# A streaming encoder step on eight cores: squares summed on GpSimd, sample attention by cache, norms and loads moved

## The chip, the cores and the metric

The kernel runs on all eight NeuronCores of one Trainium2 chip. Each core is given its own half of one prompt (2048 of 4096 tokens) and four of the 32 samples (128 tokens), and no core speaks to another. The metric is the device time of the slowest core in microseconds. A core has TensorE (matmuls, into PSUM), VectorE, ScalarE, GpSimd and SyncE; here GpSimd issues the weight transfers and SyncE those of x, y and small tensors. PSUM has eight banks of 128 x 512 float32, called pb0 to pb7.

## The reference, cut to what matters

```python
def rms_norm(x, g):
    return x * rsqrt(mean(x * x, -1) + EPS) * g

def attention_mixer(h, ...):                 # 16 query heads, 4 key/value heads of 64
    q, k, v = split(h @ w_qkv);  q = rms_norm(q, q_g);  k = rms_norm(k, k_g)
    # prompt: a chunk of 64 reads itself and the two before; sample: its 128 cached rows and itself
    s = q @ k.T / 8 - slope[head] * |t - s|
    o = exp(s) @ v / (sum(exp(s)) + exp(sink))
    return o @ w_o

def gmlp_mixer(h, ...):                      # half = 3072, spatial chunks of 128
    u, v = split(gelu(h @ w_uv));  v = rms_norm(v, v_g)
    return (u * (tril(w_s) @ v + b_s)) @ w_out

def trunk(x, p, ...):                        # layer 0: attention, layer 1: gMLP
    for i in range(2):
        h = h + mixer_i(rms_norm(h, g_mix[i]))
        h = h + square(relu(rms_norm(h, g_ffn[i]) @ w1[i])) @ w2[i]
        h = h + sigmoid(rms_norm(h, g_ple[i]) @ w_gate[i]) * (p[i] @ w_proj[i])
```

Outputs are y of prompt and sample, the last 128 key and value rows, the rolled caches of the samples, and the normalised v rows of the sample.

## The kernel before, in words

Activations lie transposed: hT holds 8 chunks of 128 features by up to 1152 tokens in float32, nT the normalised bfloat16 copy. A core works through its tokens in two halves ("stages", st 0 and 1) of 1024, the second with the 128 sample tokens. Tokens are taken in groups: gi 0 and 1 of 512, in the second half also gi 2 of 128 (the sample); in the first half a halo "h" of 128 tokens before the core's own serves only for keys and values. A row `128x512` is so work on a large group, `128x128` on the sample or halo.

Each half goes through both layers: norm n0 and the q, k, v projections; attention by tiles of 128 tokens and key/value heads; W_o (`wo`); MLP (`w1`, `w2`); the gate (`pg`); the gMLP (`vv`, `uu`, `sp`, `wx`); a second MLP and gate. The order is one Python list, ORDER, of small steps, and each engine runs its part of every step in the order of that list; semaphores alone join them. So a step that waits holds up everything behind it on its engine. Lists are interleaved by `merged`, which weighs given costs.

A norm takes: `sq`, ScalarE squares a chunk of hT into one of three buffers sq (line 933); `nm`, TensorE multiplies it with a matrix of 1/1024, adding over the eight chunks in one bank (line 734); `rs`, ScalarE makes the reciprocal root by Ln and Exp (989, 991); `ap`, VectorE applies it to eight chunks (1094). For fn0 and fn1, the norms of the MLPs, `cp` copies h times the gain to nT at once (980) and the root is multiplied in at the eviction of w2 (1168); these need no `ap`. pn0 and pn1 are the gates' norms, gn the gMLP's. Heads are normed likewise by `hb`: square, one matmul (756), Ln, Exp, apply.

In attention, `sc` puts the distances by a matmul with the identity (777) and the keys' products (785) into bank 4 or 5, ScalarE takes the exponential (1024), `pv` multiplies with values (799), `tr` transposes. For the sample, `ss` does this five times per key/value head, once for each of four caches against all 128 queries with the foreign ones masked out, and once for its own keys (811, 815), then `spv` (827).

Weights pass through a ring of six buffers wr. GpSimd requests block i when the last matmul of block i - 6 is done (1266). At the end of the first half SyncE stores y chunk by chunk and, after the eighth, requests x of the second half into hT for this group (1277); a copy xp of the first group's x was requested before, so that its norm runs under the gates. VectorE clears the keys' tile at the head of each half (1082).

## Time and profile before

| what | value |
|---|---|
| runs, us | 2196.75 median, 2194.41 to 2542.53, three runs |
| profiled execution | 2195.28 us |
| its span, slowest core | 2194.2 us (cores 2187.2 to 2194.2) |
| granted TensorE clock, mean | 0.977 |
| TensorE matmul busy | 2017.0 us, 92% |
| VectorE, ScalarE, GpSimd busy | 864.4, 771.7, 78.5 us |
| matmuls | 11984, of which 248 with the ones matrix |

Stages by the first matmul of each, in us: projections 22, scores 78, W_o's end and w1 202, w2 313, gate 427, gMLP 470, wx 659, w1 745, w2 857, gate 970, second half 1011, its scores 1064, sample 1185, w1 1245, w2 1370, gate 1504, gMLP 1566, wx 1777, w1 1884, w2 2009, gate 2144, end 2194. Busy time of TensorE is modelled at the ends, since matmuls overlap; the distance from one start to the next is the better measure of what one costs. A wait in brackets is the idle time before an instruction and who ended it.

### The profile page before, as it was taken

The page shows a single profiled execution, that of the slowest core. Times are in us where ns is not written, and L with a number is a line of the kernel's source. Part 1 is how long each engine was busy: PE and PEld are TensorE (multiplying, and loading weights), DVE is VectorE, ACT ScalarE, POOL GpSimd, SP SyncE. Part 2 cuts the span into 40 slices and gives each one's busy share as a digit, 9 for nine tenths or more (in the row PEclk, how much of TensorE's full clock was granted, in tenths as well). Part 3 has the DMA queues.
Part 4 walks back from the last instruction along what each step waited for, and adds up shares of the span by engine and source line. Part 5 has one row for each costly group of instructions (what it writes and reads, how often), then busy time and mean ns, then how long its engine had stood idle before and what let it go on. Part 6 is the DMA issues. An engine that isn't in the chain of part 4 may idle for free.

```text
span 2194.2 us, 34831 instructions; the slowest of 8 cores (2187.2 to 2194.2 us)
## 1 busy us (share of the span) xinstructions
PE 2017.0 (92%) x11984; PEld 1026.4 (47%) x11984; DVE 864.4 (39%) x1751; ACT 771.7 (35%) x1605; POOL 78.5 (4%) x150
## 2 busy tenths in 40 slices
PE   4888999989999999998777799999899999999998
PEld 1454444446554444443444455444465544555444
DVE  2444331374562243245333244125646631243126
ACT  3665320253322332024665433003534322332013
POOL 0000000000000000001000000000000000000000
PEclk8899999999999999999999999999999999999999
DMA  8622443334334544358130243321454334333312
GB/s 171 120 40 39 77 77 68 63 53 87 69 62 82 93 75 76 61 109 204 35 66 1 39 78 59 68 53 30 80 90 87 59 57 78 66 70 68 59 20 87
DMA packets 39232, 157.97 MB, mean 72 GB/s; under 512 B 6280, under 2 KB 10760, under 8 KB 28552
## 3 DMA queue, kind: packets, MB, share of 16 engines
q0 software_dynamic: 22784, 129.15, 33.2%
q1 hardware_dynamic: 16280, 26.60, 4.0%
q8 instruction: 103, 1.69, 0.3%
q14 instruction: 65, 0.53, 0.1%
HBM read 273.86 MB, written 11.80 MB: 130 GB/s over the span
## 4 chain that ended last, share of the span: by engine, by line
PE 80%; DVE 6%; ACT 6%; issue 5%; DMA 3%; ACTq 0%; DVEq 0%; SPq 0%; POOL 0%; POOLq 0%
PE pb L857 21%; PE pb L867 20%; PE pb L921 8%; PE pb L899 7%; PE pb L891 7%; PE pb L883 4%; PE pb L848 3%; PE pb L748 2%; ACT sq L933 2%; DVE nT L1094 2%; PE pb L734 2%; DMA hT<-xT 2%; PE pb L777 1%; PE pb L785 1%; PE pb L910 1%
## 5 line engine op out<-in xcount | busy, mean ns | idle before, releaser
L867 PE MATMUL pb<-arena,wr 128*128 128x512 bf16 (+1 forms) x2560 | 481.7, 347 | 0.0
L857 PE MATMUL pb<-nT,wr 128*128 128x512 bf16 (+1 forms) x2560 | 471.5, 347 | 0.2
L867 PEld LDWEIGHTS pb<-arena,wr 128*128 128x128 bf16 x2560 | 228.8, 98 | 242.4 <-issue 0.8
L857 PEld LDWEIGHTS pb<-nT,wr 128*128 128x128 bf16 x2560 | 229.1, 98 | 241.7 <-issue 0.7
L1159 DVE TENSOR_TENSOR arena<-ad 128x512 bf16<-128x512 f32 x320 | 190.3, 612 | 290.3 <-ACT ad L1031 290.3
L933 ACT ACTIVATE sq<-hT 128x512 bf16<-128x512 f32 (+1 forms) x232 | 128.1, 556 | 460.8 <-DVE hT L1170 429.4
L1031 ACT ACTIVATE ad<-pb 128x512 f32<-128x512 f32 x320 | 163.7, 532 | 304.1 <-PE pb L857 301.4
L899 PE MATMUL pb<-nT,wr 128*128 128x512 bf16 (+1 forms) x960 | 194.9, 351 | 6.2 <-ACT arena L1057 6.2
L1168 DVE TENSOR_TENSOR tp<-pb,rstd 128x512 f32<-128x512 f32 (+1 forms) x80 | 48.9, 612 | 362.7 <-PE pb L867 362.3
L921 PE MATMUL pb<-arena,wr 128*128 128x512 bf16 (+1 forms) x960 | 183.7, 349 | 2.1 <-DVE tp L1216 2.1
L891 PE MATMUL pb<-wr,nT 128*128 128x384 bf16 x1088 | 180.2, 328 | 3.9 <-DVE nT L1094 3.8
L734 PE MATMUL pb<-sq,ones_d 128*128 128x512 bf16 (+1 forms) x248 | 87.1, 355 | 68.4 <-ACT sq L933 67.5
L883 PE MATMUL pb<-nT,wr 128*128 128x512 bf16 (+1 forms) x640 | 136.1, 357 | 10.4 <-DVE ad L1178 10.2
L891 PEld LDWEIGHTS pb<-wr,nT 128*128 128x128 bf16 x1088 | 106.8, 98 | 76.4 <-issue 7.8
L1146 DVE TENSOR_TENSOR hT<-pb,hT 128x512 f32<-128x512 f32 (+1 forms) x80 | 48.9, 612 | 223.5 <-PE pb L921 158.8
L921 PEld LDWEIGHTS pb<-arena,wr 128*128 128x128 bf16 x960 | 86.2, 98 | 94.4 <-issue 5.1
L980 ACT ACTIVATE nT<-hT,cn_t 128x512 bf16<-128x512 f32 (+1 forms) x80 | 52.5, 656 | 202.9 <-DVE hT L1146 202.9
L899 PEld LDWEIGHTS pb<-nT,wr 128*128 128x128 bf16 x960 | 84.0, 99 | 78.6 <-issue 9.6
L748 PE MATMUL pb<-nT,wr 128*128 128x512 bf16 (+1 forms) x400 | 101.3, 382 | 13.7 <-DVE nT L1094 11.8
L1188 DVE SCALAR_TENSOR_TENSOR tp<-arena 128x384 bf16<-128x384 bf16 x136 | 75.2, 558 | 87.4 <-ACT arena L1042 87.4
L1057 ACT ACTIVATE arena<-pb 128x512 bf16<-128x512 f32 (+1 forms) x120 | 63.0, 534 | 123.4 <-PE pb L899 118.9
L1024 ACT ACTIVATE arena<-pb 128x256 bf16<-128x256 f32 (+1 forms) x336 | 94.1, 360 | 25.0 <-PE pb L785 19.0
(113 smaller groups left out, 1580.5 us busy)
## 6 DMA issues: line engine op xcount, KB each, us to landing
wr<-w POOLq DMA_DIRECT2D x64, 1024.0 KB, 9.0
wr<-w_v POOLq DMA_DIRECT2D x16, 768.0 KB, 9.0
wr<-w_u POOLq DMA_DIRECT2D x16, 768.0 KB, 7.5
wr<-w_x POOLq DMA_DIRECT2D x16, 768.0 KB, 7.5
hT<-xT SPq DMA_DIRECT2D x32, 256.0 KB, 7.7
wr<-w_g POOLq DMA_DIRECT2D x8, 1024.0 KB, 8.8
...
```

The lines of the kernel that those rows point to most:

```text
L734: pe.matmul(pb[b][:, 0:n], ones_d[:], sqr[(i - 1) % 3][:, 0:n], start=(c == 0), stop=(c == 7)).then_inc(stat, 1)
L748: ins = pe.matmul(out[:, 0:n], w[:, kc, f0:f0 + 128], x, start=(kc == 0), stop=(kc == 7))
L857: ins = pe.matmul(out[:, 0:n], w[:, kc, f % 4 * 128:(f % 4 + 1) * 128], nT[:, kc, t0:t0 + n], start=(kc == 0), stop=(kc == 7))
L867: ins = pe.matmul(out[:, 0:n], w[:, f, :], hid[:, f, t0:t0 + n], start=(f == 0), stop=(f == 31))
L883: ins = pe.matmul(out[:, 0:n], wg[:, kc, dc % 4 * 128:(dc % 4 + 1) * 128], nT[:, kc, t0:t0 + n], start=(kc == 0), stop=(kc == 7))
L891: ins = pe.matmul(out[:, 0:384], nT[:, kc, t * 128:(t + 1) * 128], w[:, kc, :], start=(kc == 0), stop=(kc == 7))
L899: ins = pe.matmul(out[:, 0:n], w[:, kc, j * 128:(j + 1) * 128], nT[:, kc, t0:t0 + n], start=(kc == 0), stop=(kc == 7))
L921: ins = pe.matmul(out[:, 0:n], w[:, f, :], prd[f // 3][:, f % 3, t0:t0 + n], start=(f == 0), stop=(f == 23))
L933: act.activation(sqr[(i - 1) % 3][:, 0:n], src, AF.Square).then_inc(sqs, 1)
L1024: ins = act.activation(Pu[slot][:, half, i * n:(i + 1) * n], pb[b][:, i * n:(i + 1) * n], AF.Exp, scale=float(SLOPES[h]))
L1031: act.activation(r[:, 0:n], pb[b][:, 0:n], AF.Relu).then_inc(ev[b], 1)
L1159: dve.tensor_tensor(hid[:, f, t0:t0 + n], r[:, 0:n], r[:, 0:n], ALU.mult).then_inc(hids, 1)
```

## The change

1. **One matmul with ones per norm** for fn0, fn1, pn0, pn1: ScalarE squares chunk 0 into an accumulator, GpSimd adds the squares of chunks 1 to 7, and TensorE multiplies the sum once. n0, nh and gn keep eight matmuls.
2. **GpSimd squares x** for the halo and for the later groups' n0 (`psq`), in place of ScalarE.
3. **The norm's tail** (matmul, root, eight applications) goes into slots of two applications behind later steps; with three groups, the tails of groups 1 and 2 are both behind gates.
4. **W_o in halves** of four matmuls, in banks 0 and 1, and scores of tiles 4 to 7 and of the sample get bank 2 as a third. The first group's projections rotate over five banks.
5. **The sample**: one score job per head for all caches, where each cache meets its own 32 queries, exponentials written into zeroed blocks pz; eight jobs instead of twenty. Its q and k projections are joined to 512 and 256 columns and moved from tiles 0 to 3 to tiles 4 to 7.
6. **Loads**: x of the second half is requested chunk by chunk, two stores behind; the first weights wait for two chunks of x, not four. GpSimd clears keys and value borders.

```diff
+def by_chunk(ph, gi):
+    return ph in ("gn", "n0", "nh")
+def norm_tail(st, ph, gi, lag=0):
+    out = [[] for _ in range(lag)] + [([] if by_chunk(ph, gi) else [("nm", st, ph, gi)]) + [("rs", st, ph, gi)]]
     if not ph.startswith("fn"):
-        out += [("ap", st, ph, gi, c) for c in range(8)]
+        out += [[("ap", st, ph, gi, c), ("ap", st, ph, gi, c + 1)] for c in range(0, 8, 2)]
     return out
+def pooled_norm(st, ph, gi):
+    out = [[("psq", st, ph, gi, c)] for c in range(2)]
+    out += [[("nm", st, ph, gi, c)] + ([("psq", st, ph, gi, c + 2)] if c < 6 else []) for c in range(8)]
+    return out + norm_tail(st, ph, gi)
...
 def blocks8(kind, st, tag, ph, ng):
...
-        wait = [("nm", st, ph, gi, dc)] + (norm_tail(st, ph, gi) if dc == 7 else [])
-    return out, wait
+        wait = unslot(norm_tail(st, ph, gi)) if dc == 7 and gi == 0 else []
+    return out, [norm_tail(st, ph, gi, gi if ng == 3 else 1) for gi in range(1, ng)]
...
     if st == 0:
-        out += merged((qkv[:10], 32768), (norms[:9], 8192))
-        qkv = qkv[10:] + qkv_bundles(0, "h", 128, halo=True)
-        out += flat(b for pair in zip(qkv, norms[9:], strict=True) for b in pair)
+        out += flat(threaded(qkv_bundles(0, 0, 512), doubled(pooled_norm(0, "nh", "h")), 9))
+        out += flat(qkv_bundles(0, "h", 128, halo=True))
+        rest = [(slot, 1600) for slot in pooled_norm(0, "n0", 1)]
     else:
-        out += flat(qkv[:9])
-        for i in range(6):
-            out += flat(qkv[9 + i:10 + i] + norms[3 * i:3 * i + 3])
+        qkv = threaded(qkv_bundles(st, 0, 512), doubled(pooled_norm(st, "n0", 2)), 0)
+        out += flat(threaded(qkv, pooled_norm(st, "n0", 1), 4))
...
+    if last:
+        wo = qkv_bundles(st, 2, 128) + wo
+    out += merged((attn_bundles(st, range(4, 8)), 58000), (wo, 45000 if last else 33000))
...
         elif k == "sc":
-            take(s, [4, 5])
+            take(s, [4, 5] if s[2] < 4 else [4, 5, 2])
...
# ScalarE
+                if c == 0 and not by_chunk(ph, gi):
...
+                    act.activation(accview(st, ph, gi), hview(s, c), AF.Square).then_inc(sqs, 1)
+                else:
+                    square(s, hview(s, c), n)
# TensorE, sample scores
+                    for b4 in range(4):
+                        lo = t * 128 + 32 * b4
+                        ins = pe.matmul(oq[:, :, b4, :], kcz[:, b4, g * 128:(g + 1) * 128], qT[:, c0:c0 + 4, lo:lo + 32], start=False, stop=(b4 == 3))
# GpSimd
+        after = {("psq", 0, "n0", 1, 7): [3, 4, 5]}
...
+        for s in ORDER:
+            if s[0] == "clear":
...
+                pool.memset(kz, 0.0).then_inc(kvi, 1)
...
+            elif s[0] == "psq":
...
+                pool.tensor_tensor(tph[(i - 1) % 2][:, 0:n], hview(s, c), hview(s, c), ALU.mult).then_inc(psqs, 1)
+            if s[0] == "sq" and s[4] > 0 and not by_chunk(*s[2:4]):
...
+                pool.wait_ge(sqs, SQ[s])
+                if c > 1:
+                    pool.wait_ge(sus, SU["sq", st, ph, gi, c - 1])
+                pool.tensor_tensor(x if c == 7 else accview(st, ph, gi), accview(st, ph, gi), x, ALU.add).then_inc(sus, 1)
...
+            for i in after.pop(job, []):
+                load_block(i)
# SyncE
-                if st == 0 and dc == 7:
-                    for c in range(8):
+                if st == 0 and dc >= 2:
+                    for c in range(dc - 2, dc - 1 if dc < 7 else 8):
                         sp.wait_ge(ys[gi][c], 16)
                         load_x(1, gi, c)
```

What order this gives is seen at three places. On TensorE, the first projections of the program stood so behind the first norm (L734 the matmul with ones, its 128x128 form the halo's; L748 keys and queries, L764 values, L756 the head norms):

```order
L734 MATMUL pb<-sq,ones_d 128x512 x8
L748 MATMUL pb<-nT,wr 128x512 x12
L756 MATMUL pb<-sq,blk 128x512
L748 MATMUL pb<-nT,wr 128x512 x4
L734 MATMUL pb<-sq,ones_d 128x128
L764 MATMUL pb<-wr,nT 128x256 x8
L756 MATMUL pb<-sq,blk 128x512
L734 MATMUL pb<-sq,ones_d 128x128
L764 MATMUL pb<-wr,nT 128x256 x16
L734 MATMUL pb<-sq,ones_d 128x128
```

```order
L885 MATMUL pb<-sq,blk 128x512
L893 MATMUL pb<-wr,nT 128x256 x8
L885 MATMUL pb<-sq,blk 128x512
L893 MATMUL pb<-wr,nT 128x256 x16
L878 MATMUL pb<-nT,wr 128x512 x20
L885 MATMUL pb<-sq,blk 128x512
L878 MATMUL pb<-nT,wr 128x512 x8
L885 MATMUL pb<-sq,blk 128x512
L878 MATMUL pb<-nT,wr 128x512 x8
L885 MATMUL pb<-sq,blk 128x512
L878 MATMUL pb<-nT,wr 128x512 x4
L858 MATMUL pb<-tp,ones_d 128x128 x2
```

The halo's matmuls with ones (now L858, from tile tp) have left the keys, values and first queries, and stand behind the fifth query projection.

On VectorE, from the last part of the last w2 to the gate of the second half (L1168 and L1170 evict w2, L1094 applies a norm, L1178 and L1180 are the gate's):

```order
L1094 SCALAR_TENSOR_TENSOR nT<-hT,cn_t,rstd 128x512 x8
L1168 TENSOR_TENSOR tp<-pb0,rstd 128x512
L1170 TENSOR_TENSOR hT<-tp,hT 128x512
L1168 TENSOR_TENSOR tp<-pb1,rstd 128x128
L1170 TENSOR_TENSOR hT<-tp,hT 128x128
L1094 SCALAR_TENSOR_TENSOR nT<-hT,cn_t,rstd 128x512 x8
L1168 TENSOR_TENSOR tp<-pb2,rstd 128x128
L1170 TENSOR_TENSOR hT<-tp,hT 128x128
L1178 TENSOR_TENSOR ad2<-pb6,ad2 128x512
L1180 TENSOR_TENSOR hT<-hT,ad2 128x512
```

```order
L1328 TENSOR_TENSOR hT<-tp,hT 128x512
L1326 TENSOR_TENSOR tp<-pb7,rstd 128x128
L1328 TENSOR_TENSOR hT<-tp,hT 128x128
L1326 TENSOR_TENSOR tp<-pb0,rstd 128x128
L1328 TENSOR_TENSOR hT<-tp,hT 128x128
L1336 TENSOR_TENSOR ad0<-pb1,ad0 128x512
L1338 TENSOR_TENSOR hT<-hT,ad0 128x512
L1336 TENSOR_TENSOR ad1<-pb6,ad1 128x512
L1338 TENSOR_TENSOR hT<-hT,ad1 128x512
L1336 TENSOR_TENSOR ad2<-pb0,ad2 128x512
L1338 TENSOR_TENSOR hT<-hT,ad2 128x512
L1246 SCALAR_TENSOR_TENSOR nT<-hT,cn_t,rstd 128x512 x2
```

The eight applications of group 1 stood ahead of the last small eviction; now (L1246) the first two of them stand behind the third gate.

On GpSimd, the first weight requests of the program before (L1266) and now (L1421):

```order
L1266 DMA wr<-w_kv 128x4096
L1266 DMA wr<-w_q 128x4096 x2
L1263 DMA bias<-cbias 128x1152
L1266 DMA wr<-w_o 128x4096 x2
L1266 DMA wr<-w 128x4096
L1240 DMA pT<-pTd 128x2x1024
```

```order
L1421 DMA wr<-w_kv 128x4096
L1421 DMA wr<-w_q 128x4096 x2
L1425 DMA bias<-cbias 128x768
L1438 MEMSET arena 128x4608
L1439 MEMSET arena 128x36
L1456 TENSOR_TENSOR tp<-arena 128x128 x8
L1456 TENSOR_TENSOR tp<-hT 128x512 x8
L1421 DMA wr<-w_o 128x4096 x2
L1421 DMA wr<-w 128x4096
L1398 DMA pT<-pTd 128x2x1024
```

The requests for W_o, the first block of w1 and p (L1398) have sixteen squares of x (L1456) and the clearing (L1438, L1439) ahead of them.

## Rows read from the trace of the kernel before

**Rows 1.** The page, part 1: busy us, share of the span, instructions.

```profile
PE 2017.0 (92%) x11984; PEld 1026.4 (47%) x11984; DVE 864.4 (39%) x1751; ACT 771.7 (35%) x1605; POOL 78.5 (4%) x150
```

**Rows 2.** Windows: stretch, length, busy PE PEld DVE ACT POOL, PEclk, DMA share, GB/s.

```profile
0.00:77.90 77.90, 41.05 (x173) 17.30 (x173) 23.64 (x44) 36.79 (x73) 5.22 (x14) 0.89 0.90 173
77.90:134.00 56.10, 49.33 (x442) 29.44 (x443) 27.58 (x71) 38.34 (x99) 1.61 (x3) 0.91 0.43 82
134.00:202.40 68.40, 54.30 (x468) 30.61 (x466) 28.69 (x73) 40.18 (x98) 1.06 (x2) 1.00 0.09 17
...
1010.80:1064.40 53.60, 35.03 (x138) 13.95 (x138) 25.07 (x35) 30.91 (x57) 5.81 (x9) 0.87 0.75 134
1064.40:1132.30 67.90, 55.91 (x541) 36.17 (x541) 29.66 (x88) 47.61 (x133) 1.60 (x3) 0.95 0.29 53
1132.30:1185.00 52.70, 40.83 (x396) 24.90 (x394) 20.14 (x61) 29.11 (x80) 0.00 (x0) 0.94 0.02 5
1185.00:1244.90 59.90, 40.32 (x333) 23.37 (x331) 12.13 (x30) 31.22 (x116) 1.06 (x2) 0.89 0.03 4
1504.30:1566.20 61.90, 50.75 (x264) 24.61 (x264) 40.37 (x75) 34.42 (x60) 0.59 (x2) 0.89 0.14 26
2144.10:2194.20 50.10, 42.29 (x241) 20.70 (x241) 33.49 (x66) 16.50 (x30) 0.00 (x0) 0.97 0.26 95
```

**Rows 3.** The chain of waits, whole span: start us, length us, what.

```profile
28.95 9.96 DMA arena<-xhT
...
202.47 110.63 PE pb L857 x512
...
1019.38 25.68 DMA hT<-xT
```

**Rows 4.** Timeline of TensorE in a w2 stage, second half: start us, length us.

```profile
1410.36 7.07 PE L867 MATMUL pb<-arena,wr 128*128 128x512 bf16 x32
...
1417.48 1.95 PE L867 MATMUL pb<-arena,wr 128*128 128x128 bf16 x32
```

**Rows 5.** Groups by line and shape: count, busy us, mean ns, idle before.

```profile
L734 PE MATMUL pb<-sq,ones_d 128*128 128x512 bf16 x192 | 74.6, 393 | 40.8 <-ACT sq L933 39.9
...
L734 PE MATMUL pb<-sq,ones_d 128*128 128x128 bf16 x56 | 12.5, 224 | 27.7 <-ACT sq L933 27.6
```

**Rows 6.** TensorE waits in w2, wx, w2, second half: us, times, longest.

```profile
PE pb L734 <- ACT sq L933: 4.1, 7, 0.6
...
PE pb L734 <- ACT sq L933: 5.9, 8, 0.8
...
PE pb L734 <- ACT sq L933: 4.4, 7, 0.9
```

**Rows 7.** Groups by line and shape, VectorE and GpSimd.

```profile
L1170 DVE TENSOR_TENSOR hT<-tp,hT 128x512 f32<-128x512 f32 x64 | 44.3, 693 | 6.6
...
L1229 POOL TENSOR_SCALAR_AFFINE_SELECT ad<-ad 128x128 f32<-128x128 f32 x1 | 0.3, 287 | 0.2 <-POOL ad L1227 0.2
```

**Rows 8.** Timeline of VectorE, then TensorE, second half, first gate.

```profile
1503.69 5.39 DVE L1094 SCALAR_TENSOR_TENSOR nT<-hT,cn_t,rstd 128x512 bf16<-128x512 f32 x8 [1.71 <-ACT rstd L991]
...
1512.99 3.57 PE L883 MATMUL pb<-nT,wr 128*128 128x512 bf16 x8 [1.99 <-DVE ad L1178]
```

**Rows 9.** Timeline of TensorE, first projections: start, length, idle before.

```profile
22.07 5.22 PE L748 MATMUL pb<-nT,wr 128*128 128x512 bf16 x12 [7.10 <-DVE nT L1094]
...
39.50 0.27 PE L734 MATMUL pb<-sq,ones_d 128*128 128x128 bf16 x1 [11.13 <-ACT sq L933]
```

**Rows 10.** TensorE's waits from 134.0 to 202.4, and from 1185.0 to 1244.9.

```profile
PE pb L777 <- ACT arena L1024: 9.2, 9, 1.9
...
PE pb L811 <- ACT arena L1024: 7.3, 4, 2.1
```

**Rows 11.** Groups by line and shape, ScalarE: exponentials of prompt and sample.

```profile
L1024 ACT ACTIVATE arena<-pb 128x256 bf16<-128x256 f32 x256 | 79.1, 384 | 19.7 <-PE pb L785 19.0 <-issue 0.2
...
L1024 ACT ACTIVATE arena<-pb 128x128 bf16<-128x128 f32 x80 | 15.0, 283 | 5.3 <-PE pb L815 5.3
```

485 lines of the change are left out of this document (307 added, 178 removed).

## The prediction

> **What bounds the kernel now.** I read the page first: TensorE is busy for 92% of the span, no other engine for 40% [rows 1]. So the time is the sum of TensorE's work and of TensorE's gaps, and the question for every edit is which of the two it shortens. Next the windows by stage. In the long MLP and gMLP stages TensorE has no gap worth naming; seven stretches at the head of each half and at the MLP gates do [rows 2]. Last the timelines and waits inside those stretches.
>
> The unit price is from the chain: 512 matmuls of 512 columns in 110.63 us are 0.216 us each [rows 3]. In a w2 stage a group of 32 begins at 1410.36 and the next at 1417.48, 7.12 us later: 32 x 0.216 = 6.91, and one matmul of squares with ones [rows 4]. A 128-column matmul costs 1.95/32 = 0.06 us [rows 4]. With these two prices, and others by their columns (256 at 0.108, 384 at 0.162, 65 at 0.04), I add up the matmuls that the program places in each stretch. That is "work" below; a stretch's length less its work is "gap" (it holds the half-rate clock too).
>
> Before, in us: 0 to 77.9, first matmul of the projections at 22.07, so 55.8 with 28.7 of work, gap 27. 77.9 to 134.0: 56.1, work 44.2, gap 12. 134.0 to 202.4: 68.4, work 52.4, gap 16. The second half: 1010.8 to 1064.4: 53.6, work 25.1, gap 28.5. 1064.4 to 1132.3: 67.9, work 50.2, gap 18. To 1185.0: 52.7, work 36.8, gap 16. To 1244.9: 59.9, work 32.3, gap 27.6. Together 414 us with 269.7 of work and 144.7 of gap. The lengths are [rows 2].
>
> **The change, part by part.**
>
> *Squares summed ahead of TensorE.* There were 248 matmuls with ones, 192 of 512 columns and 56 of 128 [rows 5]. Those of the norms fn0, fn1, pn0 and pn1 go from eight to one per token group: 16 groups of 512 and 4 of 128, times seven, so 112 x 0.216 + 28 x 0.06 = 25.9 us of work. Of this, two w2 stages and one wx stage in each half are free of other limits: 3 x 14 x 0.216 = **9.1 us** in the first half, 3 x (14 x 0.216 + 7 x 0.06) = **10.3 us** in the second. The remaining 6.5 us are in the W_o part of the stretches above.
>
> In the second half each of these matmuls also waited. With three token groups, a square's matmul stands behind a sample matmul group of only 1.95 us [rows 4], and ScalarE's square is not ready: in the three stages 4.1 + 5.9 + 4.4 = **14.4 us**, up to 0.9 at a time [rows 6]. With one matmul at the end of the chain, these waits go whole. What is late next is the sum itself, priced below.
>
> *What an addition on GpSimd costs.* No row has a two-input elementwise operation on GpSimd. The nearest are its one-input select of 128 elements, 287 ns, 1.15 us if 512 cost four times as much, and VectorE's two-input addition of 512, 0.69 us [rows 7]. Bounds: 0.69 and, at double the one-input price, 2.3 us; I take 1.2, the side of GpSimd's own row. (The Trainium skill, GPSIMD Engine Reference, section 4.1, advises against GpSimd for two-input elementwise work, as about half as fast as VectorE; by that rule and the 4497 ns for 2048 elements of its section 3.1 an addition of 512 is 1.12 us, an estimate, and the choice of engine would cost 4 x 0.43 us at the gates. No run here shows it yet.) In w2 and wx one addition has 5 to 7 us, so 84 of the 112 large ones are covered; were they not, rival 5 applies. On the path lies only the last addition before each matmul with ones where a gate waits for it: four w2-to-gate passages at 1.2, **+5 us** (0.69 gives 3, 2.3 gives 9).
>
> *The gate in the second half.* Before, the eight applications of group 1's norm stood in one run on VectorE (5.39 us from 1503.69), ahead of the last small eviction; behind it came that chunk's square, and TensorE then waited 1.99 us for a gate's bank [rows 8]. The new order puts two applications behind each gate. I take 5 us at each of the two such gates, the most of that run of 5.39 that could hold TensorE up (1.99 of the wait shown, the rest at the last square and in the half-rate clock that follows): **-10 us**. They are 61.9 and 50.1 us long now [rows 2].
>
> *Start of the program.* TensorE begins at 22.07 and stops for 11.13 us at 39.50: the matmul with ones for the halo's squares stands between the projections, and its input lands at 28.95 + 9.96 = 38.9 [rows 3, 9]. Now they stand behind the fifth of eight q projections, and those of the later group's x between the first scores. That removes the wait; weights start after two chunks of x instead of four, 1 us earlier. What stays: the first 12 matmuls run at half rate (5.22 us for 2.6 [rows 9]), and the halo's norm is applied just before its key projection. I take a gap of 6 in place of 27. Squaring x on GpSimd (1.2 us each) paces the scores at 77.9 to 134: gap 8 instead of 12.
>
> *Attention with W_o.* The scores wait for the exponentials of the two score banks: 9.2 us in nine waits between 134.0 and 202.4 [rows 10]. Now three banks and W_o in halves between them. Exponentials take 0.384 us x 2 for each score job [rows 11], 24.6 us for four tiles against 35 of work, so ScalarE can follow. Gap 9 instead of 16 in the first half; in the second 8 instead of 16.
>
> *Head of the second half.* x of group 1 was requested in one burst after all eight stores, and its fifth chunk took 25.68 us from 1019.38 [rows 3]; the matmuls with ones behind it stood in TensorE's order. Now chunk c is requested once chunk c's store has landed, two gates later: the first at about 1005, ahead of W_o's weights. The clearing of keys leaves VectorE (GpSimd has nothing else there), and five banks serve the projections. What is late next: the eight applications of group 1's norm in one run, 6 us, before its projections. Gap 10 instead of 28.5. The following stretch loses the sample's small q and k projections to the next one and keeps gap 11 of 18.
>
> *Sample attention.* Twenty score jobs become eight. 48 of the 80 exponentials of 128 columns go, 48 x 0.283 = 13.6 us of ScalarE [rows 11], and 5.4 us of matmuls (8.9 to 3.5). TensorE waited 7.3 us at its scores [rows 10]; its whole gap is 27.6. Gap 11 instead of 27.6. GpSimd clears the zero blocks long before, under the attention of the prompt.
>
> After, then: work 27.0 + 45.9 + 49.2 + 25.1 + 44.2 + 41.1 + 25.1 = 257.6, which is 12.1 less; gap 6 + 8 + 9 + 10 + 11 + 8 + 11 = 63, which is 81.7 less; start 1 earlier. **Sum of the stretches -94.8.**
>
> **Sum.** -94.8 - 9.1 - 10.3 - 14.4 - 10 + 5 = -133.6. The profiled execution takes 2195.3 us (span 2194.2), 1.5 us below the median of the runs, 2196.75. 2195.3 - 133.6 = **2062 us**. What is certain of this is small: 19.4 of matmuls in covered stages, 12.1 in the stretches and 14.4 of waits, 46 us; the other 88 depend on how well three engines interleave.
>
> **Rivals.**
>
> 1. *The stretches stay bound by the interplay.* Gaps in attention come from loops (score, exponential, bank free) and from engines that take their jobs in order. For it: ScalarE is busy 38.3 of 56.1 us there and TensorE 49.3 [rows 2], both have gaps, neither bounds. If half of the 81.7 is kept: 2062 + 41 = 2103 us. Chance 0.22.
>
> 2. *VectorE and GpSimd hinder each other.* Where both read SBUF at the same time one stops for the other: VectorE's additions of 0.69 us and norm applications would each wait up to 1.2 us. Nothing in the rows shows it, since GpSimd computes nothing now. Price: half of the 16 large squares and 28 large additions in the stretches, 22 x 0.6 = 13, and two at each of four gates, 5: +18, 2080 us. As much if DMA keeps x late: the engines' share is 0.75 over that stretch [rows 2], and x at 1045 again would give back 18 us. Chance 0.12. The Trainium skill, SBUF — State Buffer, section "SBUF: two separate sides", has such a rule: an exclusive lock for the whole instruction when VectorE has two SBUF inputs. By that rule the applications of norms, not the MLP, would pay.
>
> 3. *Deeper.* The gaps fall to 40, since the clock stays up once TensorE is fed: 2062 - 23 = 2039 us. Chance 0.1.
>
> 4. *Less than 2% in all.* Only the certain 46 us, less 5: 2154 us. Chance 0.03.
>
> 5. *GpSimd becomes the chain: slower.* It adds in program order, weight requests stand in the same queue, and ScalarE's squares wait for the addition three back. While an addition takes under 7.1 us, w2 and wx cover it; but the 28 large ones at W_o have about 1.9 us each. At t us the loss is 28 x (t - 1.9) + 84 x (t - 7.1). It eats the gain at t = 6.7 and is 2% slower from t = 7.4: at 7.5, 157 + 34 = 191, so 2253 us. The nearest rows, doubled, are three times below that. Chance 0.03.
>
> **Numbers.** Forecast 2062 us with chance 0.5; the rivals 0.22, 0.12, 0.1, 0.03, 0.03. About 2% (44 us) is what a measurement of this kernel can tell from no change. The range 2030 to 2118 takes in the first three rivals and the bounds 0.69 and 2.3 of the addition (-2 and +4 at the gates, up to 16 more in the stretches), and leaves out a fuller loss of interplay and the last two. Faster needs under 2153: the forecast and rivals 1 to 3, 0.94; same 0.04, rival 4 and the lower end of rival 5; slower 0.02, the rest of it.
>
> **What would show it.** Matmuls with ones: 108, and none waiting in w2 or wx of the second half. GpSimd's 512-element operations near 1.2 us. No wait of TensorE over 2 us between 22 and 50 us. x of group 1 landed by 1030 or its counterpart, about 60 us after the gates begin. First w1 matmul at about 166 us (202.4 now); from the end of the gates to w1 in the second half 175 us (234 now). The sample's stretch near 36 us. If VectorE's two-input operations last longer or start late beside GpSimd's, rival 2 is right; if the stretches end late with ScalarE and TensorE both at 70 to 85%, rival 1.

## The result, and the profile after

The changed kernel takes **2101.09 us** (median of four executions; the three undisturbed ones 2097.45 to 2102.16). Some executions of every kernel are slower, the cores of one half of the chip showing a lower granted clock, so every ratio here compares the undisturbed ones alone. Against the kernel before, the ratio is **0.9564**, 95% interval 0.9536 to 0.9592: it is faster by 4.4%. Its profiled execution took 2100.0 us where 2062 were forecast and 2195.3 were before: 95.3 us gained of 133.6. It lies inside the range of 2030 to 2118.

The page of the changed kernel, part 1 (compare [rows 1]): busy us, share of the span, instructions.

```profile
PE 1973.2 (94%) x11764; PEld 1010.2 (48%) x11764; DVE 859.1 (41%) x1744; ACT 750.0 (36%) x1505; POOL 258.5 (12%) x329
```

TensorE lost 44 us of busy time, GpSimd gained 180, and nobody but TensorE comes near to bounding the kernel. The windows of the changed kernel, by the same stretches as [rows 2]: stretch, length, busy PE PEld DVE ACT POOL, granted clock, DMA share, GB/s.

```profile
0.00:57.40 57.40, 35.87 (x164) 16.61 (x164) 18.18 (x37) 28.16 (x49) 12.18 (x22) 0.95 0.86 182
57.40:126.00 68.60, 53.92 (x452) 32.56 (x451) 28.89 (x75) 41.06 (x103) 10.04 (x13) 0.87 0.62 110
126.00:182.30 56.30, 51.64 (x451) 29.48 (x450) 27.59 (x72) 36.93 (x95) 15.05 (x13) 0.96 0.07 13
987.60:1038.40 50.80, 34.06 (x139) 14.12 (x138) 17.21 (x30) 21.54 (x38) 20.93 (x26) 0.83 0.78 156
1038.40:1102.10 63.70, 50.36 (x443) 30.22 (x444) 28.88 (x75) 39.79 (x102) 0.00 (x0) 0.89 0.01 4
1102.10:1151.00 48.90, 42.26 (x479) 29.23 (x476) 23.67 (x74) 31.60 (x89) 7.43 (x8) 0.97 0.41 74
1151.00:1179.90 28.90, 26.32 (x248) 16.50 (x247) 11.57 (x29) 22.56 (x68) 12.22 (x13) 0.94 0.01 2
1430.00:1491.60 61.60, 49.68 (x267) 24.87 (x264) 41.67 (x76) 38.87 (x65) 3.55 (x6) 0.92 0.22 39
2049.00:2099.00 50.00, 41.42 (x246) 20.10 (x242) 34.14 (x66) 20.62 (x35) 1.98 (x3) 1.00 0.27 96
```

Set beside the forecast (work plus gap), in us:

| stretch | forecast | measured | off by |
|---|---|---|---|
| start to the first scores | 54 | 57.4 | +3 |
| scores with group 1's q, k, v, first half | 54 | 68.6 | **+15** |
| scores with W_o, and W_o alone | 58 | 56.3 | -2 |
| head of the second half | 35 | 50.8 | **+16** |
| scores with group 1's q, k, v, second half | 55 | 63.7 | **+9** |
| scores with W_o, second half | 49 | 48.9 | 0 |
| the sample's attention | 36 | 28.9 | -7 |
| four gate stages, to before | -5 | +0.8 | **+6** |
| w2 and wx, to before | -33.8 | -38.4 | -5 |

The gates are measured here to the next stage's first matmul. Before the change, 2.2 us of wait stood between the last gate of the first half and that matmul (1010.8 to 1013.0), which the forecast counted with the head of the second half. Counted its way, the four gate stages grew by 3.0 and are 8 off. The w1 stages and the gMLP in front of wx grew by 2.1 together, which the forecast left out. With these the rows add up to the 38 us.

The MLP and W_o did nearly what the sum said. The start took 3 us more. Three stretches and the gates took 47 us more than forecast; the sample, W_o and w2 with wx took 14 less. The rows that show the largest, TensorE's waits in 57.4 to 126.0, in 1038.4 to 1102.1 and in 987.6 to 1038.4 (what waited, for whom; us in total, times, longest):

```profile
PE pb L893 <- DVE arena L1269: 5.3, 2, 2.8
...
PE pb L893 <- DVE arena L1269: 6.0, 2, 3.1
...
PE pb L858 <- POOL tp L1456: 8.2, 3, 3.2
```

The first two are value projections that wait for a bank, until VectorE has read a key projection out of it. The third is the matmul with ones that waits for GpSimd's square, which itself waits for x. The timeline of GpSimd there:

```profile
1011.22 1.04 POOL L1456 TENSOR_TENSOR tp<-hT 128x512 bf16<-128x512 f32 x1 [2.46 <-DMA hT<-xT]
1013.50 1.04 POOL L1456 TENSOR_TENSOR tp<-hT 128x512 bf16<-128x512 f32 x1 [1.24 <-DMA hT<-xT]
1018.99 1.04 POOL L1456 TENSOR_TENSOR tp<-hT 128x512 bf16<-128x512 f32 x1 [4.45 <-DMA hT<-xT]
```

x of group 1 is complete at 1027.5, 81.7 us after the gates begin. The forecast said about 60.

A word on measuring: the times are those of the slowest core. For each stage I also give the median of the eight cores. At the head of the second half the two differ: before, all cores took 51.4 to 51.7 us; now the median takes 41.5 and the slowest 50.9. Most of what the median core won there, the slowest did not win.

### The profile page after: what moved, and what is told of

Read it like the earlier page. It is cut to its first block, busy times and chain, and to the rows that moved or that the text cites. A ratio compares the mean times of both kernels' runs of the same rounds, so it can differ in the third digit from the quotient of the medians.

```text
span 2099.0 us, 34464 instructions; the slowest of 8 cores (2084.0 to 2099.0 us)
## 1 busy us (share of the span) xinstructions
PE 1973.2 (94%) x11764; PEld 1010.2 (48%) x11764; DVE 859.1 (41%) x1744; ACT 750.0 (36%) x1505; POOL 258.5 (12%) x329
## 4 chain that ended last, share of the span: by engine, by line
PE 82%; DVE 5%; DMA 4%; issue 4%; ACT 4%; POOL 1%; SPq 0%; DVEq 0%; ACTq 0%; POOLq 0%
PE pb L994 22%; PE pb L1004 22%; PE pb L1058 9%; PE pb L1028 8%; PE pb L1036 8%; PE pb L878 3%; DMA yT<-hT 3%; PE pb L1020 2%; PE pb L984 2%; DVE nT L1246 2%; PE pb L906 1%; PE pb L1047 1%; PE pb L914 1%; DMA hT<-xT 1%; PE pb L893 1%
## 5 line engine op out<-in xcount | busy, mean ns | idle before, releaser
L1004 PE MATMUL pb<-arena,wr 128*128 128x512 bf16 (+1 forms) x2560 | 471.9, 347 | 0.0
L1074 ACT ACTIVATE sq<-hT 128x512 bf16<-128x512 f32 (+1 forms) x188 | 105.5, 561 | 372.1 <-DVE hT L1328 349.8
L1326 DVE TENSOR_TENSOR tp<-pb,rstd 128x512 f32<-128x512 f32 (+1 forms) x80 | 48.9, 611 | 340.1 <-PE pb L1004 339.9
L1058 PE MATMUL pb<-arena,wr 128*128 128x512 bf16 (+1 forms) x960 | 180.3, 351 | 2.1 <-DVE tp L1374 2.1
L1020 PE MATMUL pb<-nT,wr 128*128 128x512 bf16 (+1 forms) x640 | 133.6, 353 | 15.9 <-DVE ad L1336 15.6
L1421 POOL DMA_DIRECT2D wr<-w x64 | 35.0, 546 | 656.0 <-PE pb L994 447.2
L1203 ACT ACTIVATE arena<-pb 128x384 bf16<-128x384 f32 x136 | 65.9, 491 | 102.9 <-PE pb L1028 102.4
```

What stands on the lines that cost most here:

```text
L1004: ins = pe.matmul(out[:, 0:n], w[:, f, :], hid[:, f, t0:t0 + n], start=(f == 0), stop=(f == 31))
L1020: ins = pe.matmul(out[:, 0:n], wg[:, kc, dc % 4 * 128:(dc % 4 + 1) * 128], nT[:, kc, t0:t0 + n], start=(kc == 0), stop=(kc == 7))
L1058: ins = pe.matmul(out[:, 0:n], w[:, f, :], prd[f // 3][:, f % 3, t0:t0 + n], start=(f == 0), stop=(f == 23))
L1074: act.activation(sqr[(i - 1) % 3][:, 0:n], src, AF.Square).then_inc(sqs, 1)
L1203: act.activation(gvn[j][:, t, :], pb[b][:, 0:384], AF.Gelu_apprx_tanh).then_inc(ev[b], 1)
```

## The experiments

All are the changed kernel with the edit shown, unless said otherwise. In brackets stands the ratio to the kernel before (the changed kernel: 0.9564) with its 95% interval.

**1. x in one burst again.**

```diff
-                if st == 0 and dc >= 2:
-                    for c in range(dc - 2, dc - 1 if dc < 7 else 8):
+                if st == 0 and dc == 7:
+                    for c in range(8):
```

> The changed kernel, but x of the second half is requested again in one burst after all eight stores of a token group, as before. The prediction's step (a request per stored chunk brings x earlier and is part of the 18 us of gap won at the head of the second half) says: first stretch of the second half 10 to 18 us longer than 50.8. The theory after reading the trace (the stores themselves land late, so the requests wait for them either way, and group 1's last chunk lands about 80 us after the gates begin in both kernels) says: that stretch within 3 us of 50.8, the whole within 4 us of the changed kernel's 2100.

2098.5 us (0.9567, 0.955 to 0.9583). The head of the second half took 44.3 us on the median core and 40.7 to 46.8 over the cores (41.5, and up to 50.9, with requests per chunk). The request per chunk bought nothing for the slowest core: the prediction's step on it falls. Nor did the other expectation hold for this stretch, which was to stay within 3 us of 50.8: in the profiled core it took 43.3. The whole stayed where it was because other stretches grew, the start alone by 3.3 (60.7 instead of 57.4).

**2. Weights and caches after x.**

```diff
             job = WLAST[WBLOCKS[i - NWB]]
+            if WBLOCKS[i] in (("wo0", 1), ("wo1", 1), ("a00", 1)):
+                job = ("psq", 1, "n0", 1, 7)
```

> The changed kernel, but the weights of W_o (two blocks), the first block of w1, p and the caches of the second half are requested only behind the last GpSimd square of group 1's x. Theory (these 4.3 MB share the DMA engines with the stores and with x, whose chunks therefore land until 1027.5): x's last chunk lands by about 1016, GpSimd's waits for x (13.3 us) fall to under 5, the first stretch of the second half is 6 to 10 us shorter than 50.8, the whole 2090 to 2094. Rival (x is late because of the stores and their order, not because of the weights): x lands within 3 us of before and the time stays at 2100 within 4 us.

2092.2 us (0.9538, 0.9515 to 0.9561). The stretch took 38.4 to 39.1 us on all cores. GpSimd's squares in this run:

```profile
1004.69 3.76 POOL L1447 MEMSET arena<- 128x2176 bf16 x2
1008.42 3.12 POOL L1458 TENSOR_TENSOR tp<-hT 128x512 bf16<-128x512 f32 x3
1012.43 1.04 POOL L1458 TENSOR_TENSOR tp<-hT 128x512 bf16<-128x512 f32 x1 [0.89 <-PE pb L858]
```

They wait for TensorE, and none for x. And the timeline of SyncE's queue, the last request of x in this run, then the one in the changed kernel:

```profile
993.76 1.99 SPq L1481 DMA_DIRECT2D hT<-xT  x3
```

```profile
1014.29 10.95 SPq L1479 DMA_DIRECT2D hT<-xT  x3
```

The last requests of x leave by 995.8 here, and not before 1014.3 to 1025.2 in the changed kernel. So x was late because its requests wait for the stores, and the stores shared the DMA engines with 4.3 MB of weights and caches that nobody needed until 1102. The theory held for the stretch, which gained 12.5 us on the slowest core and 2.5 on the median one. In the profiled core the next stretch gave back 3.4 (67.1 instead of 63.7); on the other seven it took 63.6. For the whole kernel the gain is 5.7 us by the ratio, and its interval overlaps that of the changed kernel, so this run alone does not settle it; numbers 11 and 14, set against number 3, do.

**3. Head norms of group 1's keys where they were.**

```diff
     for c in [("kp", st, gi, p) for p in range(2)]:
-        out.append(([c + (0,), c + (1,)], 8 * n))
+        if gi == 1:
+            out.append(([c + (0,)] + wait + [c + (1,)], 8 * n))
+            wait = []
+        else:
+            out.append(([c + (0,), c + (1,)], 8 * n))
         wait.append(("hb",) + c)
```

> The changed kernel, but the head norms of group 1's two key projections stand where they stood before the change: the first between the halves of the second key projection, the second behind the first value projection. Theory (with three banks, a value projection waits for the bank of the key projection whose norm was put one step later: waits of 5.3 us in 57.4 to 126 and of 6.0 us in 1038.4 to 1102.1): both waits fall to under 3 us each, the two stretches are together 6 to 10 us shorter (132.3 now), the whole 2090 to 2094. Rival (the interplay as a whole sets these stretches, the wait moves to another line): the two waits go, others grow by as much, the whole stays at 2100 within 4 us.

2086.8 us (0.9515, 0.9498 to 0.9531). The two stretches went from 68.6 to 62.0 and from 64.4 to 58.4 us (median cores). The waits behind the key's bank in them, and the window of the first (as above, the granted clock is the third number from the end):

```profile
PE pb L897 <- DVE arena L1273: 1.5, 1, 1.5
...
PE pb L897 <- DVE arena L1273: 1.4, 1, 1.4
```

```profile
57.00:119.00 62.00, 50.34 (x444) 30.99 (x450) 28.81 (x75) 40.80 (x103) 10.04 (x13) 0.91 0.68 120
```

8.4 us of these waits went (8.0 or more on every core), and 12.6 us of time on the median core (6.6 and 4.3 in the two profiled ones). The rest is not in waits: in the first stretch the granted clock rose from 0.87 to 0.91. That it rose because TensorE stopped less is argued, not shown; it also differs between cores whose waits are the same (core 3 of the changed kernel: 14.2 us of waits like core 7, clock 0.97, 65.1 us instead of 68.6). In the second stretch the profiled cores had 0.89 both times. The cause is an interplay of two edits that look unrelated: the head norm was put one step later for five banks, but group 1 still has three.

**4. Both roots in one slot.**

```diff
-    return out, [norm_tail(st, ph, gi, gi if ng == 3 else 1) for gi in range(1, ng)]
+    return out, [norm_tail(st, ph, gi, 2 if ng == 3 else 1) for gi in range(1, ng)]
```

> The changed kernel, but in the second half the reciprocal roots of groups 1 and 2 stand in one slot (lag 2 for both), so that ScalarE changes its function table twice fewer at each gate and at the passage from wx. Theory (four passages, two table loads of 1.28 us each fewer, felt only where TensorE waits for a sigmoid or a square): 26 to 24 loads of either kind fewer by 4 to 6 in all, the gates of the second half (61.6 and 50.0) shorter by 2 to 3 us each, the whole 2094 to 2097. Rival (the table loads lie beside TensorE's work): table loads fewer, time unchanged within 3 us.

2099.4 us (0.9567, 0.9551 to 0.9584); gates 60.8 and 49.9 on the median core (61.6, 49.9). ScalarE's loads of the tables for root and sigmoid fell from 28 to 24. The rival held: fewer table loads alone give nothing.

**5. The sample's gates between group 1's.** At both gates of the second half:

```diff
+    bundles, wait = ple_bundles(st, l, 0, 512, pairwise(tails[0], tails[1]))
+    out += [list(steps) for steps, _ in bundles]
+    big, wait1 = ple_bundles(st, l, 1, 512, wait)
+    little, wait2 = ple_bundles(st, l, 2, 128, [])
+    for pair in zip(big, little):
+        out += [list(steps) for steps, _ in pair]
+    return out, pairwise(wait1, wait2)
```

> The changed kernel, but at both gates of the second half the eight gates of the sample's small group stand one by one between those of group 1, not in a run behind them. Theory (the 16.5 us that the eight small gates take at the end of the gate stage, 1475.1 to 1491.6, for 8 x 0.6 us of matmuls, is the time of the loop sigmoid, product, addition, square for each chunk, not TensorE's; the prediction's 5 us per gate were looked for at the wrong place): the loop is hidden under group 1's matmuls, the gates of the second half fall from 61.6 to 50 to 53 and from 50.0 to 44 to 46, the whole 2083 to 2087. Rival (ScalarE and VectorE are the bound of the whole gate stage): the two stages fall by less than 3 us each, the whole 2095 or more.

2107.1 us (0.9604, 0.9585 to 0.9623), slower: my theory missed. The first gates fell to 55.1, but the gMLP stage behind them rose from 95.6 to 102.7, and the last gates rose to 55.8. There TensorE waits at every pair:

```profile
2081.74 1.89 PE L1028 MATMUL pb<-nT,wr 128*128 128x512 bf16 x8 [0.64 <-DVE ad L1344]
...
2085.26 1.89 PE L1028 MATMUL pb<-nT,wr 128*128 128x512 bf16 x8 [0.64 <-DVE ad L1344]
```

**6. Eight matmuls with ones again** behind w2 and wx; the sums at W_o stay.

```diff
-    return ph in ("gn", "n0", "nh")
+    return ph in ("gn", "n0", "nh", "fn1") or ph.startswith("pn")
...
-        wait = unslot(norm_tail(st, ph, gi)) if dc == 7 and gi == 0 else []
+        wait = [("nm", st, ph, gi, dc)] if dc < 7 else unslot(norm_tail(st, ph, gi)) if gi == 0 else []
```

> The changed kernel, but the squares behind w2 and wx (norms pn0, pn1, fn1) go to TensorE one by one again, eight matmuls with ones per token group, without GpSimd's additions; W_o's norm stays summed. By the prediction's terms: +9.1 in the first half's three stages, +24.7 in the second's (10.3 of matmuls and 14.4 of waits), -5 at the four gates, together 2100 + 29 = 2129, the three stages of the second half 8 us longer each. Rival (the sums cost more than the one addition at the gates, since VectorE and GpSimd hinder each other): the undone version gains back 10 or more at gates and elsewhere, the whole below 2120.

2129.8 us in the profiled execution (2133.5 in another), 29.8 more than the changed kernel; 2129 was expected. Median cores: w2 113.7 and 113.7 (110.7), wx 86.1 (83.7), in the second half w2 133.2 and 133.2 (125.0), wx 104.7 (95.5); the gates 42.8 and 41.1 (44.9, 41.7), 61.3 and 49.8 (61.6, 49.9). This confirms the largest term of the sum, and shows what GpSimd's last addition costs at the gates: 2.1, 0.6, 0.3 and 0.1 us.

**7. The squares of x on ScalarE**, same places and buffers.

```diff
-                pool.tensor_tensor(tph[(i - 1) % 2][:, 0:n], hview(s, c), hview(s, c), ALU.mult).then_inc(psqs, 1)
...
+                act.activation(tph[(i - 1) % 2][:, 0:n], hview(s, c), AF.Square).then_inc(psqs, 1)
```

> The changed kernel, but the squares of later groups' x are computed by ScalarE instead of GpSimd, at the same places of the order and into the same two buffers. Theory (it matters little which engine squares; ScalarE is 60% busy there and its square takes 0.6 us against 1.04): the first scores' stretch and the head of the second half within 3 us, the whole 2097 to 2105. The step of the change (squares off ScalarE shorten the loop of score, exponential, bank): +8 to +15 us, since 24 squares of up to 0.6 us stand again between exponentials and head norms.

2104.1 us (0.9586, 0.9567 to 0.9604): the intervals overlap. The first scores' stretch is 2.4 us longer, the head of the second half 3.7 on the median core. The whole is what the first expectation said, the head of the second half a little more: the engine of these squares is worth 2 to 6 us, and by the intervals perhaps nothing.

**8. Two score banks.**

```diff
-            take(s, [4, 5] if s[2] < 4 else [4, 5, 2])
+            take(s, [4, 5])
...
-            take(s, [4, 5, 2])
+            take(s, [4, 5])
```

> The changed kernel, but the scores of the later tiles and of the sample have two banks again instead of three. By the prediction (the third bank is part of what takes the gap of attention with W_o from 16 to 9 and the sample's from 27.6 to 11): 126.0 to 182.3 grows by 4 to 7 us, 1102.1 to 1151 by as much, the sample's stretch by 2 to 5, the whole 2110 to 2119. Rival (W_o in halves between the scores is enough): under 3 us in all, 2100 to 2103.

2108.2 us (0.9612, 0.9595 to 0.9629): 7.2 us in the first half, 3.9 in the second, 0.3 at the sample, where 2 to 5 were expected; the whole is 2 us under the range that the prediction's terms gave. The waits of the scores for the exponentials, 126 to 182.3 of the changed kernel, then 127.1 to 190.5 of this one (compare the 9.2 us of [rows 10]):

```profile
PE pb L906 <- ACT arena L1183: 1.0, 3, 0.4
```

```profile
PE pb L906 <- ACT arena L1183: 6.1, 5, 1.7
```

**9. A sixth bank at the gates** where one is free.

```diff
+            six = pool
+            if st == 0:
+                six = [0, 1, 2, 6, 7, 5]
+            elif s[2] == 1:
+                six = [0, 1, 2, 6, 7, 3]
```

> The changed kernel, but the gates draw from six banks instead of five where a sixth is free: bank 5 at both gates of the first half, bank 3 at the last gate of the second. Theory (each gate takes two banks, so with five a gate's second bank is the one whose product VectorE read two and a half gates ago, and TensorE's waits at the gate matmuls for VectorE's product, 2.8, 3.6 and 5.4 us in these three stages, are waits for banks): the waits fall to under 1 us each, the stages 44.9, 41.7 and 49.9 become about 2, 3 and 4 us shorter, the whole 2089 to 2093. Rival (the pace is that of sigmoid, product and addition; a sixth bank only moves the wait): under 1 us in each, the whole 2098 to 2102.

2100.3 us (0.9567, 0.9539 to 0.9595). The last gates of each half fell by 1.0 and 2.3 us, the first gates of the first half rose by 2.5 and wx by 1, and the head of the second half by 4.6 on the median core (46.1). Neither theory holds alone; why these lose is open.

**10. The sample's twenty score jobs.** The four masks, the keys and the exponentials are those of before.

```diff
-        out += [([("ss", st, g, kt)], 1024) for kt in range(2)]
-        if g:
-            out.append(([("spv", st, g - 1)], 1300))
+        for kt in range(5):
+            out.append(([("ss", st, g, kt)], 1024))
+        out.append(([("spv", st, g)], 2560))
```

> The changed kernel with the sample's attention as before: twenty score jobs of 128 columns for each head, with a mask for each cache, one in five a job of the sample's own keys, 80 exponentials; three score banks and the late q and k projections stay. The prediction gave this part 22 us (gap 27.6 to 11 and 5.4 us of matmuls): the sample's stretch 28.9 becomes 49 to 55, the whole 2120 to 2126. Rival (the third bank and W_o in halves took most of that gap): the stretch becomes 36 to 42, the whole 2107 to 2113.

2116.5 us (0.9643, 0.9615 to 0.9671). The sample's stretch is 44.2 us (42.4 to 47.9) instead of 28.9: 15.3 for this part, between the two expectations. Of the 31 us that the stretch lost since before, half is this part. The third bank is worth 0.3 of the rest by number 8; what gave the other 15 (W_o in halves, the moved projections, the order) was not tried apart.

**11. Edits 2, 3 and 9 together.**

> The changed kernel with three edits together: W_o's weights, the first block of w1, p and caches of the second half requested behind the last square of x; head norms of group 1's keys as before; six banks at three gates. If the gains add, and the banks give what their theory says: 2100 - 8 - 14 - 9 = 2069. If the banks give nothing: 2078. If the late weights give nothing once the head norms stand earlier: 2077 or 2086.

2077.3 us (0.9465, 0.9438 to 0.9493): in the profiled executions the gains of 2 and 3 add (9.9 and 13.1 us, and 23.4 here), the sixth bank gives nothing. By the ratios the two make 16 us alone and 22 here.

**12. Each addition twice.**

```diff
+                pool.tensor_tensor(extra[:, 0:n], accview(st, ph, gi), x, ALU.add).then_inc(exs, 1)
+                made[0] += 1
+                pool.wait_ge(exs, made[0])
                 pool.tensor_tensor(x if c == 7 else accview(st, ph, gi), accview(st, ph, gi), x, ALU.add).then_inc(sus, 1)
```

> The changed kernel, but GpSimd makes each of its 124 additions of squares twice (once into a buffer that nobody reads), so that a step of its chain takes 2.3 us instead of 1.15. This measures how well the additions are covered (rival 5 of the prediction: cover ends at 1.9 us behind W_o and at 7.1 us behind w2 and wx). By that formula: 28 x 0.4 = +11, and +1.2 at each of six passages where the last addition is on the path, +7: 2118. Theory after the traces (behind W_o a chunk has 2.5 us or more, so 2.3 is still covered): only the passages, +3 to +7, 2103 to 2107. If VectorE loses time beside GpSimd's operations (its two-input operations take 1.1 us instead of 0.7 where they meet), w1 grows too, by 0.4 us each time: up to 5 more.

2124.0 us (0.968, 0.9656 to 0.9703): +23, more than either expectation. w2 stays at 110.7 and 125.0, so there the cover is real. The passages cost too: the gates of the first half grew by 2.8 and 1.9, the w1 stages behind the gMLP by 1.5 and 2.0. The w1 stages behind W_o grew from 111.1 to 120.2 and from 125.0 to 129.3, the sample's stretch from 28.9 to 32.7. TensorE at the first w1 of this run:

```profile
200.72 0.58 PE L861 MATMUL pb<-sq,ones_d 128*128 128x512 bf16 x1 [7.30 <-POOL sq L1470]
```

At 2.6 us a step (two additions and the hand-over) GpSimd falls behind at W_o, whose last chunks come every 1.73 us (VectorE's additions of 183.17, 184.89, 186.62 in its timeline), and the eighth sum is late. Behind W_o a step must stay under 1.73; with one addition it takes about 1.3 (half of 2.6, an estimate), with 0.4 to spare. The prediction had 1.9 for that point.

**13. Eight applications in one run** at the gates of the second half.

```diff
-        out += [[("ap", st, ph, gi, c), ("ap", st, ph, gi, c + 1)] for c in range(0, 8, 2)]
+        out += [[("ap", st, ph, gi, c) for c in range(8)]] if ph == "pn1" and st == 1 or ph == "pn0" and st == 1 else [[("ap", st, ph, gi, c), ("ap", st, ph, gi, c + 1)] for c in range(0, 8, 2)]
```

> The changed kernel, but at both gates of the second half the eight applications of a group's norm stand in one run again, as before the change, instead of two behind each gate. The prediction's step (the run of 5.39 us held TensorE up by 5 us at each of the two gates) says: the stages 61.6 and 49.9 become about 5 us longer each, the whole 2110. Theory after the traces (neither stage became shorter with the change, 61.9 and 50.1 before; what paces them is the return of banks and, in the small group, the loop of each chunk): under 1.5 us each, the whole 2098 to 2103.

2103.4 us (0.9599, 0.9565 to 0.9633). The last gates rose from 49.9 to 54.1, the first by 0.2: I was wrong, splitting the run is worth 4.2 us at the last gates. But these were 50.1 before, with the run. Something had to cost as much. VectorE's timeline at the last gates before the change, in this run, and in the changed kernel (for the first gates before, see [rows 8]):

```profile
2143.51 5.39 DVE L1094 SCALAR_TENSOR_TENSOR nT<-hT,cn_t,rstd 128x512 bf16<-128x512 f32 x8 [1.71 <-ACT rstd L991]
```

```profile
2059.34 5.38 DVE L1246 SCALAR_TENSOR_TENSOR nT<-hT,cn_t,rstd 128x512 bf16<-128x512 f32 x8
```

```profile
2053.40 0.69 DVE L1336 TENSOR_TENSOR ad<-pb,ad 128x512 f32<-128x512 f32 x1 [3.13 <-ACT ad L1198]
...
2058.91 0.69 DVE L1336 TENSOR_TENSOR ad<-pb,ad 128x512 f32<-128x512 f32 x1 [2.62 <-ACT ad L1198]
...
2060.32 1.41 DVE L1246 SCALAR_TENSOR_TENSOR nT<-hT,cn_t,rstd 128x512 bf16<-128x512 f32 x2
```

Before, the run began 0.6 us ahead of the first gate (2144.1). Now the applications begin 11.3 us after it (2049.0), and VectorE idles before them.

**14. Edits 2 and 3, and the sixth bank only at each half's last gates.**

```diff
+            six = pool + [3 if st else 5] if s[2] else pool
```

> The late weights and the early head norms together, and six banks only at the second gate of each half (where they took 1.0 and 2.3 us off), not at the first gate of the first half (where they added 2.6). Expected: 2077.3 - 2.6 - 1 (the same in wx behind it) = 2074; if the 2.6 us were noise of the profile, 2077.

2076.8 us (0.9465, 0.9448 to 0.9482), the same as number 11. The last gates took 40.4 and 47.8 (41.7 and 49.9), so the sixth bank has 3.4 us at most of what this run gained. Number 3 alone has 0.9515, and the intervals do not meet: the late weights give the larger part of these 11 us.

**15. Number 14 with paired gates at the end alone.**

```diff
+    if len(grp) < 3 or l == 0:
+        for gi in range(len(grp)):
...
+    bundles, wait = ple_bundles(st, l, 0, 512, pairwise(tails[0], tails[1]))
```

> The same as e14_combined_l1, and at the last gate stage alone the small group's gates stand between those of group 1. In e5_gates_paired this made the stage 5.9 us longer, with TensorE waiting 0.64 us for a bank at each pair. If banks are the cause (theory), a sixth bank, which makes a pair of gates of four banks fit, takes the waits away: the last stage 43 to 46 in place of 48, the whole 2 to 5 us below e14_combined_l1. If VectorE's product and addition are the pace (rival), the stage stays at 53 to 56 and the whole is 5 to 8 us above it.

The ratio is 0.9472 (0.9451 to 0.9492), the last gates 51.4 us against 47.8. The sixth bank took the waits of number 5 away (a pair now takes 2.72 us, matmuls only), but the first gates of the stage wait for banks instead, up to 1.35 us. Pairing doesn't pay.

**16. The norms one gate earlier.**

```diff
-    return out, [norm_tail(st, ph, gi, gi if ng == 3 else 1) for gi in range(1, ng)]
+    return out, [norm_tail(st, ph, gi, gi - 1 if ng == 3 else 1) for gi in range(1, ng)]
```

> The changed kernel, but in the second half the norms of groups 1 and 2 end one gate earlier (lag 0 and 1 instead of 1 and 2): matmul with ones and reciprocal root of group 1 behind the first gate. Theory (the change split the applications, worth 4 us by e13_apply_one_run, but also moved them from the end of w2, where before they began at 2143.51, 0.6 us ahead of the first gate, to behind the third gate, at 2060.32, 11.3 us after it; VectorE idles 3.1 and 2.6 us in between; what one gave the other took): applications two by two in that idle time, the last gates 49.9 becomes 46 to 48, the first ones 61.6 become 59 to 61, the whole 2094 to 2098. Rival (GpSimd's last addition and the table loads of ScalarE now hold TensorE up at the first gates): no change or up to 3 us longer.

The ratio is 0.96 (0.9577 to 0.9623), the gates 63.1 and 51.6: longer by 1.5 and 1.7, the rival. ScalarE and TensorE in the last gates show why: the root (L1140), with its table loads, now stands in front of the second sigmoid (L1198) and not of the third, and TensorE waits for the bank that this sigmoid's product frees.

```profile
2059.53 1.28 ACT L1140 ACT_TABLE_LOAD   x1
...
2062.25 1.28 ACT L1198 ACT_TABLE_LOAD   x1
2063.55 0.60 ACT L1198 ACTIVATE ad<-pb 128x512 f32<-128x512 f32 x1
```

```profile
2065.09 3.53 PE L1020 MATMUL pb<-nT,wr 128*128 128x512 bf16 x8 [2.31 <-DVE ad L1336]
```

**17. Number 14 with number 16.**

> e14_combined_l1 with the same earlier norms. If e16_tails_early gains g us, this is 2076.8 - g; by the theory 2071 to 2075.

0.9475 (0.9456 to 0.9494), gates 62.0 and 49.4: again 0.7 and 1.6 longer.

**18. Number 14, with group 1's norm ended in w2, as before, and the applications split.**

```diff
+    tails = [norm_tail(st, ph, gi, gi if ng == 3 else 1) for gi in range(1, ng)]
+    if ng == 3 and kind == "w2":
+        out += unslot(tails[0][:3])
+        tails[0] = tails[0][3:]
+    return out, tails
```

> e14_combined_l1, but in the second half group 1's norm behind w2 ends at the end of w2, as before the change: matmul with ones, root and the first two applications ahead of the first gate, the others two by two behind the first three gates; group 2's stays. This gives the split applications their old early place. Theory (the late place cost what the split gained): no sigmoid waits for a root of group 1, the last gates 47.8 become 44 to 46, the first 61.3 become 58 to 60, the whole 2070 to 2074. Rival (at the end of w2 the matmul with ones waits for the last square and GpSimd's addition, 1 to 2 us with TensorE idle, and the root still delays the first sigmoid): the stages together within 2 us of 109, or longer, the whole 2076 to 2082.

**2072.7 us** (0.9444, 0.943 to 0.9457), the fastest of all. Every core took 57.5 us for the first gates (61.3 in number 14) and 44.1 for the last (47.8); each w2 stage grew by 1.6. TensorE, then VectorE, at the passage:

```profile
2026.79 0.38 PE L867 MATMUL pb<-sq,ones_d 128*128 128x512 bf16 x1 [1.10 <-POOL sq L1475]
```

```profile
2028.77 1.42 DVE L1255 SCALAR_TENSOR_TENSOR nT<-hT,cn_t,rstd 128x512 bf16<-128x512 f32 x2 [1.98 <-ACT rstd L1151]
```

The matmul with ones waits 1.10 us for GpSimd, the term that the prediction took at 1.2; then the gates win 3.8 and 3.7, 4.3 more than the two w2 stages pay.

## Why the prediction missed its number and held its range

The range held partly by luck: the stretches that came out shorter than forecast made up for 14 of the 52 us that the others took more.

- **Matmuls with ones, 19.4 us, and the waits behind squares, 14.4 us: right.** 108 such matmuls, the count in the groups by shape being 64, 16, 12 and 16, against the 192 and 56 of [rows 5]; no wait for a square in w2 and wx of the second half; number 6 gave 29.8 back where the terms made 29. Why w2 and wx gained 38.4 and not 33.8 is not separated.
- **An addition on GpSimd, 1.2 us: right**, 1.15 to 1.27 in the mean of its four groups of 512; four passages at 1.2 were +5, number 6 shows 3.1.
- **Start: the mechanism right, the gap 10 instead of 6.** TensorE stops nowhere for over 2 us between 22 and 50 us; 57.4 against 54. What was late is named in the text: the halo's norm, two waits of 1.35 and 1.22 us for its application.
- **W_o and the third bank: right**, 56.3 and 48.9 against 58 and 49; number 8 shows that the bank carries 11 us of the two.
- **Sample: too cautious**, 28.9 against 36. I kept 11 us of gap, 4 were left. Number 10 prices the eight jobs at 15.3.
- **Gap 8 at the first scores and 11 at their counterpart: failed**, +15 and +9. I priced the pace of squares and did not see that this part also moves each key's head norm one step later. The term stood at nothing, though the first order shown for TensorE has the step (the head norm L756 inside the second key projection, L885 behind it) for group 0. Group 0 got five banks with it, group 1 kept three, and its value projections wait. Number 3 puts 12.6 of the 24 us there. What remains (62.0 against 54, 58.4 against 55) is stops of up to 3 us and a clock of 0.89 to 0.91; its cause is not separated.
- **Gap 10 at the head of the second half: failed**, +16. I took the time of a request for the time of a landing. A request per chunk waits for its own store, and stores and x share the engines with weights; I had even put "ahead of W_o's weights" as a gain. Number 2 shows the cause and gives the stretch in 38.4 to 39.1, near the 35. On the median core it was 41.5 with no cure, so most of the 16 is the slowest core's. This half of rival 2 came true; it had 0.12 with the rest of it.
- **The gates of the second half, -10: failed**, -0.4. The mechanism is real (4.2 us at the last gates by number 13), but the same edit carried the norm's end from w2 into the gates. I read the order of the applications and not their place. With the place put back, number 18 gains 7.5 at the gates, pays 3.2 in w2 and keeps 4.3 of the 10.
- **Rival 1** has the number, 2103, by luck, and only part of the cause. Of 144.7 us of gap, 96.9 remain, not 63. But over half of what stayed was no loop between engines: it had two single causes, one in a table of steps and one in a DMA queue, and went with them.
- **Rival 2, VectorE beside GpSimd: seen, small.** The changed kernel's timeline of VectorE, then of GpSimd:

```profile
185.23 1.33 DVE L1317 TENSOR_TENSOR arena<-ad 128x512 bf16<-128x512 f32 x1 [1.92 <-ACT ad L1190]
186.76 0.69 DVE L1317 TENSOR_TENSOR arena<-ad 128x512 bf16<-128x512 f32 x1 [0.20 <-ACT ad L1190]
```

```profile
184.87 1.15 POOL L1464 TENSOR_TENSOR sq<-rstd,sq 128x512 bf16<-128x512 f32 x1
```

The same operation takes 1.33 us beside GpSimd's and 0.69 alone; the ten norm applications that met one took 1.12 us on average, not 0.745. Additions with an input in PSUM kept their 0.69. That agrees with the rule of the Trainium skill (SBUF — State Buffer, section "SBUF: two separate sides"), whose lock holds, among others, for VectorE's operations with two SBUF inputs beside one of GpSimd that reads SBUF. The row above is of w1, though: the prediction had said that the MLP would not pay, but its multiplications too have two SBUF inputs, and the four that met GpSimd took 1.03 us on average. All such excess is about 5.5 us of VectorE's time, hardly any on the path, since w2 and wx, where most additions stand, leave VectorE idle.

Of the 38 us, then: 11 to 13 for the head norm's place (by the ratio and by the two stretches of number 3), 6 to 12 for weights ahead of x (number 2, in the same way), together 22 by number 14's ratio, and 4 for the norm's place at the gates after its wait in w2 is paid (number 18). Up to 3.4 of the 22 can be the sixth bank's, which is no part of the change or of the forecast. That brings the kernel to 2072.7, 11 above the forecast. These 11 are not located one by one; in number 18 the first scores and their counterpart still have 10 more than forecast, and the sample has 6 less.
